# A plan of which engine empties each PSUM bank, gates written two banks further ahead of the mixing, and fp16 gating intermediates

## The diff under test

1. **A plan.** `pace` is replaced by two lists worked out ahead: `PE_TO[r]`, how far PE's fills have come at tick r, and `DO_TO[r]`, how far ACT and DVE have emptied. A sum now counts in the pace (each batch's sums as much as two scores). At the sums the plan gives PE 9,000 columns before the first sum, 1,500 between two sums and 2,600 behind the last, as far as `can_begin` allows: a fill may begin only if its bank was emptied by a piece of an earlier tick, or is emptied early.
2. **Early banks.** `sums_plan` names up to two fills per batch (77 in all) that DVE copies to SBUF right after its last product (`dve_empty`), whoever had them before. 40 of these were ACT's and 11 are z or z_a fills. For an early gate ACT then takes the sigmoid in place from SBUF; for an early u or v it squares the copy; for an early z or z_a it takes the sigmoid of the copy, and DVE multiplies two fp16 tiles.
3. **Later mixing.** The gates of two column blocks, not one, stand ahead of s; the gates of block m+2 now stand behind the up projections of block m.
4. **fp16.** `xv`, `tm` (u and the products) and `wq` (gelu arguments) become fp16 and the squares for the layernorm get buffers of their own. The layernorm divides by 64 early (two small DVE operations of 16 elements more per tile). The product of s and the gated u follows its own s.
5. **Output.** The first output matmul of a tile waits for six of the eight column blocks of the merged tile, the seventh and eighth matmul for the rest.

```diff
+    xv = [uview(40 * KB + KB * i, KB, F16) for i in range(4)]
+    tm = [uview(62 * KB + KB * i, KB, F16) for i in range(4)]
+    wq = [uview(70 * KB + KB * i, KB, F16) for i in range(2)]
-        B_ORDER += [("ga", t, 0), ("gb", t, 0)] + [("s", t, fc) for fc in range(4)]
+        B_ORDER += [("ga", t, 0), ("gb", t, 0), ("ga", t, 1), ("gb", t, 1)] + [("s", t, fc) for fc in range(4)]
+            if oc < 6:
+                B_ORDER += [("ga", t, oc + 2), ("gb", t, oc + 2)]
...
+    AHEAD, BETWEEN, BEHIND, PSTEP, DSTEP, NEARLY, SLACK = 9000, 1500, 2600, 9000, 20000, 2, 1
+        while len(mine) < n and dve_can(FILLS[done + len(mine)], done):
+            mine.append(FILLS[done + len(mine)])
+        for step in [AHEAD] + [BETWEEN] * (m - 1) + [BEHIND]:
+            to.append(reach(done, done, to[-1], min(to[-1] + step, PACE[-1][1])))
...
     def pe_main(e):
                 if kind == "z":
                     pe_z(e, x)
-                    along.to(pace(r + 1))
                 else:
-                    along.among_sums(pace(r))
                     pe_c(e, x)
+                along.to(pe_to(r + 1))
...
-                if m == 0:
-                    e.wait_ge(v_m, 8 * t + 8)
                 for c in range(8):
+                    if m == 0 and c in (0, 6, 7):
+                        e.wait_ge(v_m, 8 * t + (6, 7, 8)[(0, 6, 7).index(c)])
...
+                if x in EARLY:
+                    emptied(e, *x)
+                    s_ = (sga if kind == "ga" else sgb)[m % 2]
+                    e.activation(out=s_, in_=s_, func=AF.Sigmoid).then_inc(a_g, 1)
+                    continue
...
     def dve_main(e):
-            along.to(pace(r))
-            if r < NTK and ENT[r][0] == "c":
-                if ENT[r - 1][0] == "z":
-                    dve_pr(e, ENT[r - 1][1])
-                along.among_sums(pace(r))
+            along.to(do_to(r))
+            if r < NTK and ENT[r][0] == "c" and ENT[r - 1][0] == "z":
+                dve_pr(e, ENT[r - 1][1])
+                for x in EARLY_AT.get(r, []):
+                    dve_empty(e, x)
```

More of the change, by code:

```diff
@@ new lines, in reach, with dve_can @@
+    def reach(done, old, c0, c1):
+        f = len([c for c in START if c <= c0])
+        while f < len(FILLS) and START[f] <= c1 and can_begin(f, done, old):
+            f += 1
+        return max(c0, min(c1, START[f] - 1 if f < len(FILLS) else TOTAL))
+    def dve_can(x, done):
+        kind, a, m = x
+        if kind == "s" or kind == "vl":
+            return False
+        if kind in ("pa", "pb"):
+            return m > 0 and NO["g" + kind[1], a, m] < done
+        return kind != "v" or m > 0
@@ new lines, in build_nc @@
+    for r in range(1, NTK + 1):
+        if len(PE_TO) > r:
+            continue
+        if r < NTK and ENT[r][0] == "c":
+            EARLY_AT[r], to = sums_plan(r, NEARLY)
+            PE_TO += to
+            DO_TO += [DO_TO[-1]] * len(to)
+        else:
+            d = max(DO_TO[-1], min(ideal(r), DO_TO[-1] + DSTEP))
+            old = len([c for c in END if c <= DO_TO[max(len(DO_TO) - SLACK, 0)]])
+            while True:
+                p = reach(len([c for c in END if c <= d]), old, PE_TO[-1], max(PE_TO[-1], min(ideal(r), PE_TO[-1] + PSTEP)))
+                if d <= p:
+                    break
+                d = p
+            PE_TO.append(p)
+            DO_TO.append(d)
@@ new lines, in pe_to, with do_to @@
+    def pe_to(r):
+        return PE_TO[min(r, NTK)]
+    def do_to(r):
+        return DO_TO[min(r, NTK)]
+    GONE = []
+    NTH = {}
+    na, nv = 0, 0
+    for x in FILLS:
+        if by_act(*x) and x not in EARLY:
+            na += 1
+            GONE.append((a_f, na))
+        else:
+            nv += 1
+            GONE.append((v_f, nv))
+        k_ = ("za" if 8 <= x[2] < 12 else "mm") if x[0] == "mm" else {"u": "x", "v": "x", "ga": "g", "gb": "g"}.get(x[0], x[0])
+        NTH[x] = 1 + len([y for y in NTH if NTH[y][1] == (k_, x in EARLY)]), (k_, x in EARLY)
@@ L381, in build_nc, with nth, emptied, filled @@
+    def nth(*x):
+        return NTH[x][0]
+    def emptied(e, *x):
+        s, n = GONE[NO[x]]
+        e.wait_ge(s, n)
+    def filled(e, *x):
+        e.wait_ge(t_f, NO[x] + 1)
+    def bank(*x):
+        return FB[NO[x] % 3]
+    def bank_free(e, *x):
+        r = NO[x]
+        if r >= 3:
+            s, n = GONE[r - 3]
+            e.wait_ge(s, n)
+        return FB[r % 3]
     class Along:
@@ L1067, in dve_fill @@
                 e.wait_ge(a_sz, 4 * t + m + 1)
-                e.tensor_tensor(out=zz[m % 2], in0=bank(*x), in1=zzs[m % 2], op=ALU.mult).then_inc(v_f, 1)
+                if x in EARLY:
+                    e.tensor_tensor(out=zz[m % 2], in0=zzs[m % 2], in1=zsx[m % 2], op=ALU.mult).then_inc(v_z, 1)
+                else:
+                    e.tensor_tensor(out=zz[m % 2], in0=bank(*x), in1=zzs[m % 2], op=ALU.mult).then_inc(v_f, 1)
                 if m == 0:
```

302 lines of the change are left out of this document (172 added, 130 removed).

## The computation

```
h = rmsnorm(x);  q,k,v,z_a,u,v_b,z_b,g_a,g_b = split(h @ w_in)
y_a = stick_breaking_attention(q,k,v) * silu(z_a)       # 8 heads of 64
  # weights: exp(log_sigmoid(z) + reverse cumulative sum of log_sigmoid(-z)), causal
y_b = gelu(u) * (w_s mixed over chunks of 128 of layernorm(gelu(v_b)) + b_s) * silu(z_b)
merged = sigmoid(g_a) * (y_a @ w_up_a) + sigmoid(g_b) * (y_b @ w_up_b)
out = rmsnorm(x + merged @ w_out)
```

## Baseline

| what | us |
|---|---|
| median of 3 runs | 1884.45 (1884.33 to 1891.38) |
| the profiled execution | 1888.08 |
| its span on the slowest core | 1886.5 |
| PE busy in it | 1525.2 |
| DVE busy | 1233.2 |
| ACT busy | 1167.0 |

### Its profile

The page is one execution under the profiler, slowest core; times in us unless marked ns, Lnnn a source line. Parts: engine busy times, 40 slices in busy tenths (PEclk is TensorE's granted clock), DMA queues, the critical chain, the costliest instruction groups (busy, mean ns, idle before and its releaser), DMA issues.

```text
span 1886.5 us, 26278 instructions; the slowest of 8 cores (1867.5 to 1886.5 us)
## 1 busy us (share of the span) xinstructions
PE 1525.2 (81%) x7287; PEld 572.2 (30%) x7287; DVE 1233.2 (65%) x1617; ACT 1167.0 (62%) x1439; POOL 176.9 (9%) x164
## 2 busy tenths in 40 slices
PE   2678888889776789888978978887987897888676
PEld 1333323333222233332323323332322332333222
DVE  1323465667564966876686777688579778766844
ACT  1234667678685666866766676585677567657621
POOL 2111121111000100200110010021002002001100
PEclk9888898998897899898989998998999899999889
DMA  9578563553513223343423442332343233343213
GB/s 191 151 129 149 122 136 83 123 129 62 121 43 137 93 101 121 116 150 110 167 92 109 147 152 79 143 137 104 109 167 124 87 129 123 123 163 133 81 64 134
DMA packets 122892, 228.01 MB, mean 121 GB/s; under 512 B 49792, under 2 KB 88192, under 8 KB 115584
## 3 DMA queue, kind: packets, MB, share of 16 engines
q1 hardware_dynamic: 79536, 193.83, 30.6%
q0 software_dynamic: 43216, 32.51, 10.3%
HBM read 200.09 MB, written 53.48 MB: 134 GB/s over the span
## 4 chain that ended last, share of the span: by engine, by line
PE 57%; ACT 13%; issue 11%; DVE 10%; DMA 7%; POOL 1%; SPq 0%; ACTq 0%; DVEq 0%; POOLq 0%
PE ps L703 12%; PE ps L658 8%; PE lp L757 8%; PE ps L789 7%; PE ps L720 6%; PE ps L730 5%; PE lp L761 3%; ACT ring L932 3%; ACT X L948 2%; PE ps L661 2%; DMA dv_s<-U 2%; PE ps L690 2%; DVE ring L1211 2%; ACT L L942 2%; PE lp L771 2%
## 5 line engine op out<-in xcount | busy, mean ns | idle before, releaser
L932 ACT ACTIVATE ring<-lp 128x1024 f16<-128x1024 f32 x576 | 585.8, 1028 | 443.3 <-PE lp L757 288.3
L1211 DVE TENSOR_TENSOR ring<-ring 128x1024 f16<-128x1024 f16 x500 | 344.1, 688 | 159.8 <-ACT ring L932 153.4
L1219 DVE TENSOR_TENSOR ring<-ring,X 128x4096 f16<-128x4096 f16 x144 | 329.1, 2287 | 94.7 <-ACT X L948 94.6
L757 PE MATMUL lp<-q,kT 64*128 64x512 bf16 x1152 | 261.1, 448 | 110.9 <-ACT ring L932 62.2
L703 PE MATMUL ps<-U 128*128 128x512 bf16 x1024 | 260.8, 397 | 21.9 <-DVE U L1068 9.8
L658 PE MATMUL ps<-U 128*128 128x512 bf16 x768 | 195.2, 399 | 13.8 <-DVE U L1122 9.4
L757 PEld LDWEIGHTS lp<-q,kT 64*128 64x128 bf16 x1152 | 81.1, 132 | 361.7 <-issue 360.9
L789 PE MATMUL ps<-ring,dvb 128*64 128x512 f16 x1152 | 179.8, 441 | 13.4 <-DVE ring L1219 13.4
L1185 DVE TENSOR_TENSOR U<-ps,U 128x512 f32<-128x512 f32 x128 | 87.8, 688 | 94.4 <-PE ps L720 92.8
L696 PE MATMUL ps<-U 128*128 128x512 bf16 x512 | 132.2, 401 | 20.6 <-DVE U L1068 18.6
L720 PE MATMUL ps<-U 128*128 128x512 bf16 x512 | 136.3, 401 | 8.5 <-DMA U<-y_s 6.3
(11 more groups left out here) (82 smaller groups left out, 1550.0 us busy)
## 6 DMA issues: line engine op xcount, KB each, us to landing
U<-w_s SPq DMA_DIRECT2D x64, 768.0 KB, 4.5
U<-w_s SPq DMA_DIRECT2D x40, 1024.0 KB, 5.6
U<-x SPq DMA_DIRECT2D x60, 512.0 KB, 6.2
out<-U POOLq DMA_DIRECT2D x32, 512.0 KB, 3.0
hT_s<-U SPq DMA_DIRECT2D x8, 1024.0 KB, 4.9
U<-hT_s SPq DMA_DIRECT2D x8, 1024.0 KB, 7.3
dvb<-dv_s SPq DMA_DIRECT2D x20, 256.0 KB, 4.8
dvb<-dv_s SPq DMA_DIRECT2D x36, 128.0 KB, 3.9
```

The source lines that it names most:

```text
L757: ins = e.matmul(ps[:, hh * 512:(hh + 1) * 512], lhsT=kT[HP[hh], p, base + i:base + 128 * G:G], rhs=qb[ch % 4][HP[hh], :], start=True, sto ...
L932: e.activation(out=ring[:, k % NRING, :], in_=ZP[TICK["z", k] % 2], func=AF.Sigmoid, scale=-0.125).then_inc(a_sig, 1)
L1211: e.tensor_tensor(out=ring[:, k % NRING, :], in0=ring[:, (k - 1) % NRING, :], in1=ring[:, k % NRING, :], op=ALU.mult).then_inc(v_pr, 1)
L1219: e.tensor_tensor(out=ring[:, k:k + 4, :], in0=ring[:, k:k + 4, :], in1=Xb[s % 4].unsqueeze(1).to_broadcast([128, 4, 1024]), op=ALU.mult). ...
```

## On the chip

The edit saved 2.7% of the run time.

| | before | after |
|---|---|---|
| median of the runs, us | 1887.91 | 1835.7 |
| ratio after to before, 95% interval | | 0.9733 (0.9711 to 0.9755) |
| profiled execution, its span, us | 1888.08, 1886.5 | 1834.62, 1832.8 |
| predicted, us | | 1811 (1755 to 1872) |

The account below looks back on a forecast made before the run. PE was taken as nearest to a bound (81% busy), idle at the sums, with a stretch bound by DVE. 1888.1 - 25 - 25 + 5 - 12 - 17 = 1814, forecast as 1811 us because the profiled execution lies 3.6 above the median; range 1755 to 1872.

Parts of the forecast that it names:

- the forecast's own bracket (to 1838): Whole kernel: the forecast's main case, 1780 to 1838 us, chance 0.50.
- the gap that moves: At the sums: PE does extra fills but waits behind X for banks, the clock falls as before; about 1855 us, chance 0.22.
- the group of fills, clock and early copies, -25 - 17 + 5 = -37: At the sums: fills into the gaps -25 us, full clock kept in ten more batches -17, early copies +5.
- So nothing: On DVE before X: 35 us of new early copies cost nothing, covered by 94.6 us of waits for X.
- 12 batches at 1.3 us: Third score behind the sums: half fills waiting for their banks delay it in 12 batches, 16 us lost.
- fp16, -25: DVE-bound gating stretch: fp32 products shortened by some 0.265 us each, 34 us in all, three quarters taken.
- Mixing and output, -12: Mixing and output matmuls: later mixing covers 7.0 us of layernorm waits, the split output wait another 6.6; -12 us taken.
- The clock: Windows behind the sums: smaller gaps save the clock in ten more batches, -17 us, bounds 0 and -45.
- The slow rival: Gates two blocks ahead: ACT waits for DVE products at 96 places; about 1900 us, chance 0.10.
- the clock is kept throughout: At the sums: all gaps shrink below what lowers the clock, everything goes to its bounds; about 1755 us, chance 0.10.
- The waits for the ring's sigmoid: Scores behind the sums: a sign that the forecast is right, these waits clearly under 62 us.
- PE over 83% of the span: Profile after: a sign that the forecast is right, PE busy over 83% of a shorter span.

Follow-up runs that it names:

- the run with the plan alone: Changed kernel with its 192 fp16 products and sums in a slower form, the old order of gates and mixing and the whole output wait; ratio 1.0004 to the kernel before.
- The kernel with the plan in the first part alone: Changed kernel with slower-form products, old fill order and whole output wait, its plan kept only up to the last A fill (some 570 us); ratio 0.9999 to the kernel before.
- slow products: Changed kernel with its 192 fp16 gating products and sums issued as scalar_tensor_tensor with factor 1.0; ratio 0.9923 to the kernel before, 36 us above the changed kernel.

## Review

### Why the prediction was right and where it was wrong

The time lies in the range and on the right side, but the sum was 25 us too hopeful, and two errors partly cancel: the plan's 37 us are missing, and fp16 gave 11 more than its term. So it is partly luck that the time, 1836, still falls in the forecast's own bracket (to 1838) and not in that of the gap that moves.

- **The step that failed is the group of fills, clock and early copies, -25 - 17 + 5 = -37.** By the run with the plan alone it is 0 on balance: 25.8 us won in the first part, 21.8 lost in the second, 7.0 of them by the plan itself. In the changed kernel the parts of it that happen at the sums came as described: 56 us less waiting there, the clock kept in 20 batches more in the windows counted, the 51 copies at 0.68 us each. What failed is "So nothing" for the copies and the price of the gate products that moved behind X. I priced these by the third score alone, 12 batches at 1.3 us; 18 batches waited 2.3. And I did not price them as DVE's delay, which comes out further down: in the plan alone PE's waits at the mixing and the output rose from 36.1 to 74.5 us. I argued that a wait of 94.6 us hides 35 us of copies. The copies did not fill that wait, which is 104.3 us now; other fill work of DVE went from ahead of X to behind it. That the plan moves PE's waits from the scores and sums to the fills is shown by the two runs with and without it in the second part; that DVE's moved work is the reason is read from the timeline.
- **Part 4's order of the mixing's product had no price at all.** The kernel with the plan in the first part alone, at slow products and in the old order, may point to it, but with little: of its 14.8 us only 5.6 are idle time of PE. With fp16 products and the new order the second part is 10.0 us shorter than that of the kernel before with fp16 alone, so any cost of it is outweighed there by what the new order wins.
- **fp16, -25.** Forecast by 128 products of 0.265 us and three quarters of 34. There are 192, since the gate sums (L1190, now L1316, 683 to 417 ns) were overlooked: 51 us, of which 26 count without the plan and 36 with it. The share taken, three quarters, was near with the plan (69%) and too high without it (51%). The argument of gelu stayed at 689 ns, as forecast, and the product with a PSUM operand at 685. The Trainium skill, VectorE: DVE Perf Modes, section The perf-mode tier table, gives a product of two tensors twice the rate where all are 16-bit in SBUF, and none with an operand in PSUM; the rows agree for 512 elements less a fixed part.
- **Mixing and output, -12.** Measured 12. But the waits taken away were 26.5 and 23.3 us, which the plan had raised from 7.0 and 13.2, and 12.2 came back at the up projections. The size was right for other reasons than those given.
- **The clock** was named as a term of its own, and that mechanism is shown: 16 us for useless matmuls in the kernel before. The term has a slip: ten windows at 1.5 us are 15 us, not 17.
- **The rivals.** That the gap moves (1855) is the nearest to what happened: waits behind X did take the place of those at the sums, in the second part entirely, but the clock did not fall as it said. The slow rival did not occur: ACT waits at gate sigmoids only for PE (46.6 us), not for DVE. That the clock is kept throughout failed on the 18 batches.
- **The signs.** The waits for the ring's sigmoid (54.1 us) and for Ln (16.6), the gelu products (417 ns) and the clock behind the sums came as named. PE over 83% of the span did not: it is 82%, as its busy time fell too, by 24.3 us.

With the measured parts the sum is 36 (fp16 in place) + 12 (order) + 0 (plan), 48 us of 50. By stretches, in means over the cores, it is 25.3 won by the plan in the first part, and in the second 28.8 by fp16 and 10.0 by the new order and the rest of part 4 without the plan, less 9.3 for the plan: 54.8, the difference of the two parts in the table.

### What to carry to other kernels

Where a plan moves work of an engine from ahead of a long instruction to behind it, list that work and price its delay at the next place where it is waited for. Idle time ahead of such an instruction is free cover for new work only if the work that stood there already stays there. Measure a plan separately for each stretch with its own limit, and keep it where it pays: here in the first part only. Where PE must wait for another engine's chain of known length, harmless repeated matmuls in the gap can pay, as long as they end before the wait does: they made two kernels here 16 and 13 us faster, and showed no gain in the changed kernel, where most gaps already held a fill.

### What the runs showed of the hardware that was not expected

Behind gaps of 0.46, 0.48 and 1.90 us the window of the earlier trace rows stood at a granted clock of 0.62, so at the 1.2 GHz level for most of it. With repeated matmuls (a row of 1.30 us) and 1.03 us of idle time in place of the 1.90 the same window stayed at 1.00, the 2.4 GHz level. The Trainium skill, TensorE: Matmul & The Clock Gate, section Why this matters for your kernels, advises to leave no long idle gaps between bursts of matmuls; the traces agree in direction, and here gaps of this size did matter.

Unexplained is that PE, with the old kernel's order in the second part, was busy 9.1 us longer there in the kernel with the plan in the first part alone.
